# Recurrent stage of a hybrid attention and delta-net layer: the row factors come from memory, the correction is made with keys times state, and a tile starts every eight slots

## The edit

- The row factors (`rv1`, `rv2`, for all tiles at once) are turned once on TensorE during the attention stage, copied, stored to memory, and read back spread over all partitions by two transfers of 256 KB per tile, two tiles ahead. The stage "rb" has no work on TensorE any more; VectorE and ScalarE read the factors from on-chip memory and not from TensorE's result banks.
- The stage "w" (keys times inverse), its copy on ScalarE and the scaled keys `kbe` are gone. In their place "ks" multiplies the next tile's keys with the state; VectorE subtracts the scaled product from the scaled values (`corrected`), and "v" is then one product with the inverse.
- A preparation has 15 stages (17 before), a recurrence eight slots (nine before, "p4" and "p5" now share one), and a tile starts every eight slots; there are 80 slots (92 before).
- Buffers are dealt out in such a way that the first tiles' preparation can start as soon as the attention's logits have been read, not only when its last output has been gated; "v" of the first tile waits for that.

```diff
-PRE = ["nat", "rb", "kk", "cc"] + [f"{c}{l}" for l in LEVELS for c in "xy"] + ["w"]
+PACE = 8
...
-REC_AT = [(["v"], []), ([], ["os"]), (["p0"], []), (["p1"], ["g"]), (["p2"], ["yt"]), (["p3"], ["c"]), (["p4"], []),
-          (["p5"], []), (["p6", "p7", "fin"], [])]
-HALF = len(REC_AT)
...
+    return ["nat", "kk", "cc"] + [f"{c}{l}" for l in levels(t) for c in "xy"]
+FIRST = [0, 0] + [len(pre_list(0)) + PACE * k for k in range(NT - 2)]
+RECUR = [FIRST[t] + len(pre_list(t)) for t in range(NT)]
+REC_AT = [(["v"], []), ([], ["os"]), (["p0"], []), (["p1"], ["g"]), (["p2"], ["yt", "ks"]), (["p3"], ["c"]),
+          (["p4", "p5"], []), (["p6", "p7", "fin"], [])]
...
# SP
+            def load_rows(t):
+                if t >= 2:
+                    sp.wait_ge(g_dve, DV(t - 2, "gq"))
+                    if t > 2:
+                        sp.wait_ge(g_act, AC(t - 2, "eq"))
+                src = rv_d.rearrange("(c t h) n -> t c (h n)", c=2, h=4)[t]
+                for c in range(2):
+                    sp.dma_start(rowb[:, t % 2, c].rearrange("p h t -> p (h t)"),
+                                 src[c].partition_broadcast(128)).then_inc(s_rvl[t % 2], 16)
...
+                if i == NB - 1:
+                    sp.wait_ge(*ring_read(AT_RING["rows", 0]))
+                    sp.dma_start(rv_d, sums[0:2 * NT * 4, 0:128]).then_inc(s_rvd, 16)
+                    sp.wait_ge(s_rvd, 16)
+                    load_rows(0)
+                    load_rows(1)
...
+                if t + 1 < NT:
+                    load_rows(t + 1)
...
# ScalarE
-                        A(qd[r_], heads(2 * s_ + 1), ACT.Exp).then_inc(g_act, 1)
+                        A(qd[r_], rowb[:, s_, 1], ACT.Exp).then_inc(g_act, 1)
...
-                if stage == "w":
-                    act.wait_ge(g_pe, PE(t, "w"))
-                    if t >= 5:
-                        act.wait_ge(g_pe, PE(t - 4, "v"))
-                    nc.scalar.copy(wT[r_][:, :, 0:n], heads(2 * s_)[:, :, 0:n]).then_inc(g_act, 1)
...
# VectorE
+            dve.wait_ge(s_red, 2 * NP)
+            dve.wait_ge(s_ring, AT_RING["turn", G0[NP - 2] - 1] + 1)
             glink(V.memset(AT[0], 0.0))
...
-                V.tensor_tensor(kbe[s_][0:n], bank(2 * s_)[0:n], per_head(skbe[0:n, t], n), ALU.mult).then_inc(g_dve, 1)
...
-                dve.wait_ge(g_pe, PE(t, "rb"))
+                dve.wait_ge(s_rvl[s_], 32 * (t // 2 + 1))
...
-                V.tensor_tensor(AT[s_][0:n, :, 0:n], bank(2 * s_)[0:n, :, 0:n], all_heads(maskS[0:n, 0:n], n, n),
+                V.tensor_tensor(AT[s_][0:n, :, 0:n], rowb[0:n, s_, 0, :, 0:n], all_heads(maskS[0:n, 0:n], n, n),
                                 ALU.add).then_inc(g_dve, 1)
...
+            def corrected(t):
+                r_ = t % 4
+                dve.wait_ge(g_pe, PE(t, "ks"))
+                for h in range(HG):
+                    V.scalar_tensor_tensor(bv[r_][:, h, :], bank(4)[:, h, :], skbe[:, t, h:h + 1], bv[r_][:, h, :],
+                                           ALU.mult, ALU.add).then_inc(g_dve, 1)
...
# TensorE
+            def turn_rows():
+                pe.wait_ge(s_gd, G_CB)
+                b = fill("rows", 0)
+                turn(ps[0:2 * NT * 4, b, 0:128], rv, ident).then_inc(s_ring, 1)
...
-            pe.wait_ge(s_on, NB)
-            pe.wait_ge(s_gd, G_ALL)
+            pe.wait_ge(s_red, 2 * NP)
...
-                elif stage == "rb":
-                    for b, rv, name in ((b0, rv1, "kdec"), (b1, rv2, "bv")):
-                        pe.wait_ge(g_dve, DV(t, name))
-                        for h in range(HG):
-                            ins = turn(col(b, h, n), rv[0:n, t, h:h + 1].broadcast_to([n, 128]), ident[0:n, 0:n])
-                    ins.then_inc(g_pe, 1)
                 elif stage == "kk":
-                    pe.wait_ge(g_dve, DV(t, "gq"))
-                    if t:
-                        pe.wait_ge(g_act, AC(t, "eq"))
+                    pe.wait_ge(g_dve, DV(t, "bv"))
...
-                elif stage == "w":
-                    pe.wait_ge(g_dve, DV(t, f"ttf{levels(t)[-1]}"))
+                elif stage == "ks":
+                    pe.wait_ge(g_dve, DV(t - 1, "s"))
                     for h in range(HG):
-                        ins = mm(col(b0, h, n), kbe[s_][0:n, h, :], TTf[r_][0:n, h, 0:n], start=True, stop=True)
+                        ins = mm(col(4, h), conv4[:, 1, h, cols], S[:, h, :], start=True, stop=True)
                     ins.then_inc(g_pe, 1)
                 elif stage == "v":
-                    pe.wait_ge(g_act, AC(t, "w"))
-                    if t:
-                        pe.wait_ge(g_dve, DV(t - 1, "s"))
+                    pe.wait_ge(g_dve, DV(t, f"ttf{levels(t)[-1]}"))
+                    pe.wait_ge(g_dve, DV(t, "u" if t else "bv"))
+                    if t == 0:
+                        pe.wait_ge(s_on, NB)
                     for h in range(HG):
-                        o = ps[0:n, 4, 128 * h:128 * h + 128]
-                        ins = mm(o, TTf[r_][0:n, h, 0:n], bv[r_][0:n, h, :], start=True, stop=t == 0)
-                        if t:
-                            ins = mm(o, wT[r_][:, h, :], S[:, h, :], start=False, stop=True)
+                        ins = mm(ps[0:n, 4, 128 * h:128 * h + 128], TTf[r_][0:n, h, 0:n], bv[r_][0:n, h, :],
+                                 start=True, stop=True)
                     ins.then_inc(g_pe, 1)
```

More of the change, by code:

```diff
@@ L72 @@
 LEVELS = [2, 4, 8, 16, 32, 64]
-PRE = ["nat", "rb", "kk", "cc"] + [f"{c}{l}" for l in LEVELS for c in "xy"] + ["w"]
+PACE = 8
 def levels(t):
     return LEVELS[:3] if t == 0 else LEVELS
-REC_AT = [(["v"], []), ([], ["os"]), (["p0"], []), (["p1"], ["g"]), (["p2"], ["yt"]), (["p3"], ["c"]), (["p4"], []),
-          (["p5"], []), (["p6", "p7", "fin"], [])]
-HALF = len(REC_AT)
 def pre_list(t):
-    return [stage for stage in PRE if stage[0] not in "xy" or int(stage[1:]) in levels(t)]
-def first_slot(t):
-    return 0 if t == 0 else len(pre_list(0)) + HALF * (t - 2)
@@ L94, in stage_order @@
-def stage_order():
-    order = []
-    for slot in range(first_slot(NT + 2)):
-        def pre(t):
[L100 to L105, removed]
+    return ["nat", "kk", "cc"] + [f"{c}{l}" for l in levels(t) for c in "xy"]
+FIRST = [0, 0] + [len(pre_list(0)) + PACE * k for k in range(NT - 2)]
+RECUR = [FIRST[t] + len(pre_list(t)) for t in range(NT)]
@@ L106, in rec, with slot_list @@
+REC_AT = [(["v"], []), ([], ["os"]), (["p0"], []), (["p1"], ["g"]), (["p2"], ["yt", "ks"]), (["p3"], ["c"]),
+          (["p4", "p5"], []), (["p6", "p7", "fin"], [])]
+def slot_list():
+    slots = []
+    for slot in range(RECUR[NT - 1] + len(REC_AT)):
+        order = []
+        def pre(t):
+            k, stages = slot - FIRST[t], pre_list(t)
+            if 0 <= k < len(stages):
+                order.extend((t, stage) for stage in (["rb"] if k == 0 and t < 2 else []) + [stages[k]])
         def rec(part):
@@ L107, in rec @@
             for t in range(NT):
-                k = slot - first_slot(t + 2)
-                if 0 <= k < HALF:
-                    order.extend((t, stage) for stage in REC_AT[k][part] if t or stage in ("v", "os"))
+                k = slot - RECUR[t]
+                if 0 <= k < len(REC_AT):
+                    for stage in REC_AT[k][part]:
+                        if stage == "ks":
+                            order.extend([(t + 1, stage)] if t + 1 < NT else [])
+                        elif t or stage in ("v", "os"):
+                            order.append((t, stage))
@@ L112, in stage_order @@
+        older = [t for t in range(NT) if t == 0 or slot - FIRST[t] >= PACE]
+        for t in older:
+            pre(t)
         rec(0)
-        for t in range(1, NT):
-            if first_slot(t) > slot - HALF:
-                order += pre(t)
+        for t in range(NT):
+            if t not in older:
+                pre(t)
         rec(1)
-    return order
+        order.extend((t, "rb") for t in range(2, NT) if FIRST[t] == slot + 1)
+        slots.append(order)
+    return slots
 def pe_steps(t, stage):
@@ L121, in pe_steps @@
     return {"nat": ["kn", "vn"], "os": ["o", "s"] if t else ["s"], "p7": ["out"],
-            "fin": [], "c": [], "g": []}.get(stage, [] if stage[0] == "p" else [stage])
+            "fin": [], "c": [], "g": [], "rb": []}.get(stage, [] if stage[0] == "p" else [stage])
 def dve_steps(t, stage):
@@ L130, in dve_steps @@
         return ["tfa", "tfb", "ttfa", "ttf32"] if l == 32 else ["ttf64"]
-    return {"nat": ["kbe", "kdec", "bv"], "rb": ["ga", "gq"],
+    return {"nat": ["kdec", "bv"], "rb": ["ga", "gq"], "ks": ["u0", "u1", "u2", "u"],
             "kk": ["at", "aq"], "cc": ["t1", "tc1", "ttc1", "ttf1"], "v": ["vnew"],
@@ L139, in act_steps @@
         return [stage]
-    return {"rb": [f"{g}{h}" for g in ("ga", "gq") for h in range(4)] + (["eq"] if t else []), "w": ["w"],
+    return {"rb": [f"{g}{h}" for g in ("ga", "gq") for h in range(4)] + (["eq"] if t else []),
```

(56 more changed lines are left out.)

## What the kernel has to compute

```python
    gamma = jnp.exp(jnp.where(tri, decay[..., :, None] - decay[..., None, :], -jnp.inf))
    kb = kc * beta[..., None]
    amat = jnp.eye(CHUNK, dtype=f32) + jnp.where(strict, jnp.einsum('bhncd,bhnsd->bhncs', kb, kc) * gamma, 0.0)
    u = lax.linalg.triangular_solve(amat, vc * beta[..., None], left_side=True, lower=True, unit_diagonal=True)
    w = lax.linalg.triangular_solve(amat, kb * jnp.exp(decay)[..., None], left_side=True, lower=True,
                                    unit_diagonal=True)
    aqk = jnp.where(tri, jnp.einsum('bhncd,bhnsd->bhncs', qc, kc) * gamma, 0.0)
    ...
    def step(S, xs):
        u_i, w_i, qd_i, kd_i, aqk_i, cd_i = xs
        v_new = u_i - jnp.einsum('bhcd,bhde->bhce', w_i, S)
        o = jnp.einsum('bhcd,bhde->bhce', qd_i, S) + jnp.einsum('bhcs,bhse->bhce', aqk_i, v_new)
        S = S * cd_i[..., None, None] + jnp.einsum('bhcd,bhce->bhde', kd_i, v_new)
        return S, o
```

## Baseline

| | |
|---|---|
| median of three runs | 910.07 us (908.07 to 911.71) |
| profiled execution, its own time | 908.99 us |
| its span in the profile | 907.3 us |
| TensorE matmul busy | 842.7 us (93%) |
| VectorE busy | 611.9 us (67%) |
| ScalarE busy | 387.9 us (43%) |
| GpSimd busy | 247.4 us (27%) |
| chain that ended last | TensorE 82%, VectorE 8%, ScalarE 4% |
| mean granted TensorE clock | 0.968 of full speed |

### Profiler output for the unedited kernel

The page is one execution under the profiler, slowest core; times in us unless marked ns, Lnnn a source line. Parts: engine busy times, 40 slices in busy tenths (PEclk is TensorE's granted clock), DMA queues, the critical chain, the costliest instruction groups (busy, mean ns, idle before and its releaser), DMA issues.

```text
span 907.3 us, 16786 instructions
## 1 busy us (share of the span) xinstructions
PE 842.7 (93%) x6500; PEld 511.1 (56%) x6500; DVE 611.9 (67%) x1400; ACT 387.9 (43%) x1228; POOL 247.4 (27%) x254
## 2 busy tenths in 40 slices
PE   6999899999899999999799999977899899899897
PEld 2554344444456666666366666655766556556554
DVE  2443899999999999996475666647455456455432
ACT  3434677667954555554455554522122022022010
POOL 8000100000003645666447321013322222223200
PEclk9999999999999999999699999987699999999999
DMA  6242200130030020001010000061002101112011
GB/s 176 74 179 93 70 24 23 36 127 23 25 116 0 1 92 1 1 0 47 23 48 25 25 25 24 14 235 57 3 1 71 38 35 71 36 37 71 26 47 47
DMA packets 26624, 46.98 MB, mean 52 GB/s; under 512 B 3304, under 2 KB 10768, under 8 KB 26544
## 3 DMA queue, kind: packets, MB, share of 16 engines
q1 hardware_dynamic: 26000, 45.79, 14.7%
q0 software_dynamic: 544, 0.10, 0.3%
HBM read 35.39 MB, written 12.07 MB: 52 GB/s over the span
## 4 chain that ended last, share of the span: by engine, by line
PE 82%; DVE 8%; ACT 4%; issue 3%; DMA 1%; SPq 1%; POOL 0%; DVEq 0%; ACTq 0%
PE ps L1557 19%; PE ps L1788 12%; PE ps L1535 11%; PE ps L1412 5%; PE ps L1608 5%; PE ps L1597 4%; PE ps L1579 4%; PE ps L1691 2%; PE ps L1509 2%; PE ps L1727 2%; DVE areaQ L1262 1%; PE ps L1752 1%; PE ps L1744 1%; PE ps L1463 1%; PE ps L1683 1%
## 5 line engine op out<-in xcount | busy, mean ns | idle before, releaser
L1093 DVE TENSOR_SCALAR_CACHE_REDUCE junk<-scores,iw 128x272 bf16<-128x272 f32 (+6 forms) x224 | 213.6, 954 | 8.2
L1557 PE MATMUL ps<-areaH,areaW 128*128 128x384 f32 (+1 forms) x576 | 168.1, 455 | 1.6 <-ACT areaQ L832 1.6
L1557 PEld LDWEIGHTS ps<-areaH,areaW 128*128 128x128 f32 x576 | 109.4, 190 | 59.9 <-issue 1.8
L1788 PE MATMUL ps<-areaW,areaQ 128*128 128x512 f32 x256 | 123.1, 613 | 8.9 <-DVE areaQ L1378 8.9
L648 POOL TENSOR_TENSOR staging<-staging,areaC 128x520 f32<-128x520 f32 x60 | 88.2, 1509 | 63.3 <-ACT areaC L870 63.3
L1788 PEld LDWEIGHTS ps<-areaW,areaQ 128*128 128x128 f32 x256 | 44.9, 191 | 48.9 <-issue 37.8
L936 ACT COPY scores<-ps 128x128 f32<-128x128 f32 x35 | 9.3, 266 | 146.2 <-PE ps L1711 146.2
L665 POOL TENSOR_TENSOR areaW<-scores,tmp 128x256 f32<-128x256 f32 (+1 forms) x64 | 43.5, 704 | 79.4 <-DVE small L1179 69.3
L1412 PE MATMUL ps<-areaW,areaH 128*128 128x460 f32 (+1 forms) x144 | 59.6, 569 | 2.1 <-DVE areaH L1015 2.0
L684 POOL TENSOR_TENSOR areaH<-areaH,masks 128x512 f32<-128x512 f32 x26 | 30.1, 1159 | 106.2 <-PE ps L1711 51.2
L870 ACT ACTIVATE areaC<-areaC,small 128x520 f32<-128x520 f32 x60 | 42.5, 723 | 32.8 <-POOL staging L648 32.8
(11 more groups left out here) (259 smaller groups left out, 1417.4 us busy)
## 6 DMA issues: line engine op xcount, KB each, us to landing
areaW<-in_w_in SPq DMA_DIRECT2D x5, 2048.0 KB, 7.9
areaC<-in_x SPq DMA_DIRECT2D x8, 512.0 KB, 3.7
areaW<-in_w_out SPq DMA_DIRECT2D x2, 2048.0 KB, 10.6
areaQ<-in_x SPq DMA_DIRECT2D x8, 512.0 KB, 4.7
y<-areaQ SPq DMA_DIRECT2D x8, 512.0 KB, 2.8
gate_a_scratch<-staging SPq DMA_DIRECT2D x8, 256.0 KB, 2.3
gate_g_scratch<-staging SPq DMA_DIRECT2D x8, 256.0 KB, 2.0
areaW<-gate_a_scratch SPq DMA_DIRECT2D x8, 256.0 KB, 2.8
```

The source lines that it names most:

```text
L1093: tlink(V.tensor_scalar(junk[:, 0:n], scores[:, SC0[i]:SC0[i] + n], at, init, op, ALU.add, accum_out=cnt[:, i - 1:i]))
L1557: ins = mm(ps[:, n % 4, 0:hi - lo], wslot[:, g % 2, k, 128 * m:128 * m + 128], hT[:, k, lo:hi], start=k == 0, stop=k == KD - 1)
L1788: ins = mm(ps[:, 6 + half_, :], y, wslot[:, half_, k, :], start=k == 0, stop=k == 7)
```

## A guess before measuring

The prediction took TensorE as the limit in the kernel's last third and summed 910 - 29 (work leaving its queue) - 5 - 2 (head) + 4 (eight slots hiding less) = 880 us, range 868 to 893.

## Timing with the edit

The edit saved 2.5% of the run time.

The changed kernel takes 887.12 us (median of four runs, 883.91 to 889.76) against 909.07 us before (four runs, the three of the table above and one more, 907.42 to 911.71): a ratio of 0.9754, 95% interval 0.9712 to 0.9797, or 22 us less. The profiled execution took 886.29 us, its span is 884.5 us. In what follows "the head" runs from the end of the last attention product to the second tile's "v", and "a steady tile" from one tile's "v" to the next.

A forecast was written before the change was run, and what follows sets the result against it.

The forecast's parts named there:

- Work in TensorE's queue comes off the end: Last third of the kernel: turning of row factors and product of keys and inverse leave TensorE's queue, 28.9 us gained.
- 5 us for factors read ahead: Head: reading the row factors ahead gains 5 us beyond the work counted as leaving TensorE's queue.
- 2 for fewer slots: Head: five slots fewer before the second tile's recurrence return 2 of TensorE's 12.6 idle us.
- The reason given for the larger part: Head: keys turned at 597.88 us, full key product only at 610.55, after row factors, exponentials and a 3.25 us ScalarE wait.
- Eight slots hide less than nine: Last third of the kernel: eight slots instead of nine hide less waiting, so 4 us of the gain are given back.
- The two places that were named: Where most of the 4 us falls: output projection's second half waiting, and third tile's factors coming behind the output weights.
- The way to a slower end: Thinner slots keep TensorE's clock at 0.67 for three more tiles, each some 15 us longer: about 925 us; slower 0.05.

## Afterwards

### Why the prediction was right, and which of its terms were off

The measured 887.1 us lie in the predicted range of 868 to 893, on the side of faster, at a gain of 22 us where 30 were forecast. The terms as written, 910 - 29 - 5 - 2 + 4, add up to 878 and not to 880. The largest of them was well over what was measured, and the range was wide enough to hold that.

**Main cause.** The recurrent stage is limited by TensorE, and the change takes work out of its queue. In a steady tile (from one tile's "v" to the next) TensorE's work fell from 31.02 to 29.20 us and the tile from 33.80 to 32.15 us; with the turning of the row factors and the product of keys and inverse both put back, the work was 31.00 us again, the tile took 34.93 us and the kernel 904.5 us, 0.5% under the 908.1 us of the kernel before. So up to 17.4 of the 22 us are those two pieces. Put back alone, the turning cost 12.1 us (899.3) and the product 3.4 (890.5). The 17.4 are an upper bound: put back ahead of the keys, the turning makes TensorE wait 1.7 us per tile, where the kernel before had 0.7, and 1 us in each of seven tiles would bring the pieces to about 10 us, by estimate. So by this estimate half to four fifths of the gain is the work that left. The rest lies at the start of the stage: with both pieces back, the head (from the end of the last attention product to the second tile's "v") was still 5.6 us and the next tile 2.6 us shorter than before.

**Work in TensorE's queue comes off the end: right in kind, too large in size.** The prediction added up busy and waiting time of the two groups over the whole trace, 12.2 + 5.6 + 11.1 = 28.9 us, or 3.2 us for each of nine tiles, and expected it all. The two pieces together are worth at most 17.4. A steady tile gained only 1.65 us, for three reasons that the traces show.
- Work: the busy times of the two groups add up to 2.4 us in a steady tile and to 23.3 us, or 2.6 per tile, over the stage, the head at its lower clock included. They hold the overlap with their neighbours: put back alone, the turning added 0.98 us of work per tile and the product 0.82 us, 1.8 us in all.
- Waits: that of the turned factors (0.7 us per tile) and one of 0.4 us on ScalarE went, and two new ones of 0.7 and 0.6 us on VectorE's queue came. TensorE's idle time per tile stayed (2.78 us before, 2.95 after). One of the new ones was paid in full: with the keys times state put ahead of the turned output it went, and a tile took 31.40 us.
- Not all work is paid: the product put back alone lengthened a tile by 0.48 us, the rest went into a wait; the kernel took 890.5 us, 3.4 us more, where the sum held 11.1.

**The head: 5 us for factors read ahead and 2 for fewer slots.** The head gained 9.64 us, more than these 7 us, but the sum also held the two pieces' work there. The reason given for the larger part was not confirmed: with the factors turned on TensorE again, at nearly the same clock, the head grew by only 1.5 us, their work included; TensorE's stops in the middle of a stage were 1.4 us shorter there, and with these it is 2.9 us. The 1.5 us are no more than the head's scatter, 45.5 to 47.9 us for the same order of work in the head at mean granted clocks of 0.70 and 0.60. With both pieces back it was still 5.6 us shorter than before (49.49 against 55.10 us). New order, earlier start and the correction with keys times state are what is left to give that, and no experiment took these apart. So it is luck that the two terms add up to about the right size: most of it was put on the factors and came without them.

**Eight slots hide less than nine: 4 us given back.** This step missed. With both pieces back, TensorE's idle time per tile was 3.93 us, against 2.78 in the old order, but 1.0 of these 1.15 us is the longer wait for the turned factors, which comes from their place in the queue and not from the pace. The two places that were named did not pay: the second half of the output projection waits 1.5 us per tile before and after, and VectorE shows no wait for a transfer from the head on, so the third tile's factors were there when it came to them. For the shortened lists the sign is the other way round: with nothing else changed, a tile every nine slots took 919.4 us, 32 us more than every eight and slower than the kernel before. The tighter pace is a condition of the gain, which the prediction did not see.

**The way to a slower end: TensorE waits so often that its clock stays low, 925 us.** It did not happen in eight slots: in the traced execution the granted clock was 1.00 in all stretches from the second tile's "v" (644.8 us) on. With nine slots it did happen in part: after 4 us in which TensorE worked 2.54, the clock was 0.50 for 6 us, and such a tile took 37.4 us against 34.8 for one at full clock, with 2.8 us more work of TensorE and no more idle time. The Trainium skill ("TensorE: Matmul & The Clock Gate", Part 1, on the clock gate) says that activity releases the throttle and idleness brings it back; the trace of the nine slots agrees, with 0.50 after those 4 us, though not for every pause: a stretch of 4 us in the tile before, with 2.03 worked, was not followed by a fall.

### What to carry to other kernels

Where several engines follow one list of slots in order, close up the list when work is taken out of the limiting engine's queue, or the gain can be lost: here the same work at a tile every nine slots took 919.4 us, at eight 887.1. No other arrangement of the nine slots was tried. Price a removed group by the distance between starts in one steady tile and not by its busy time and its waits in the whole trace, and ask which other wait will show once its own is gone; here the idle time per tile went from 2.78 to 2.95 us although two of its waits were gone. A cheap next step is then to put an independent product ahead of the one that waits: with the keys times state ahead of the turned output, that took 0.75 us off a steady tile.

### What the runs showed of the hardware

- While two transfers of 2 MB and smaller loads hold the DMA engines, TensorE stops twice in the middle of a stage, for 2.14 and 2.65 us, waiting for nothing that the profile's waits show. Without the two transfers 0.6 us of such waits were left. The Trainium skill ("Runtime: NRT & Kernel Launch", "Instruction fetch mechanics") says that each engine's sequencer fetches its next block of instructions through a DMA queue of its own while it works on the current one, at a cost that is mostly hidden. The traces point to the same: they show a DMA queue of the kind "instruction", with transfers of 16 KB. In the changed kernel two of them began at 615.98 and 621.74 us, and TensorE went on 2.35 and 2.42 us later. In the traces of all eight kernels (before, changed and the six varied ones), each of the 14 stops of this kind in the head ends 2.3 to 3.0 us after such a transfer began. But the cost was in the open here: without the two large transfers the head was about 3.5 us shorter at nearly the same clock. How they cause the stops stays open, as the last 16 KB before a stop took 1.0 us with them and without.
- In two kernels with the same order of work in the head it ran at a mean granted clock of 0.70 in the one and of 0.60 in the other: TensorE worked 28.89 and 33.22 us, and the head took 45.5 and 47.9 us. A change to the head of less than that shows only against a trace with a like clock.
- Spreading the two sets of factors, 2 KB each, over 128 partitions (two transfers of 256 KB per tile) took 5.0 us to landing in the median of the whole kernel, and 10.5 us in the head beside the weights; no tile waited for it.
